# Three norm steps of the last two token tiles, one gate/up set later behind attention

## The chip, the cores and the metric

One Trainium2 chip, all 8 cores. Each core runs the same program on one element of a batch of 8. The metric is device time in microseconds of the slowest core, the median of several executions. A core has five engines with a queue each, worked through in order: TensorE (PE, matmuls), VectorE (DVE), ScalarE (ACT), GpSimd (POOL) and SyncE (SP, here only for issuing DMAs). They meet only at semaphores.

## The reference, cut to what matters

One layer over 2048 latent tokens of width 1024: Fourier mixing beside latent attention, an output projection, a normed and gated residual, then a SwiGLU feed-forward with another normed and gated residual.

```python
y_lat = jnp.concatenate([four_l, attn_l], axis=-1) @ w_out[l]
x = x + gt_m * rms_norm(y_lat, g_post_mix[l])
h2 = modulate(rms_norm(x, g_pre_ffn[l]), sh_f, sc_f)
x = x + gt_f * rms_norm(swiglu(h2, w_gate[l], w_up[l], w_down[l]), g_post_ffn[l])
# swiglu(h, ...) = (silu(h @ w_gate) * (h @ w_up)) @ w_down
```

`rms_norm` needs, for each token, the sum of squares over its 1024 columns, the inverse root of it, and a scaling by that.

## The kernel before, in words

The 2048 tokens are 16 tiles of 128. The projection `y_lat` of tiles 0 to 10 and most of their norm work is done beside attention. What is left of it, tiles 11 to 15, stands behind attention, mixed with the first part of the feed-forward. The order there is a list written out by hand: `sequence()` gives pairs of a kind and a number, and each engine walks the same list and does its share of each entry:

- `("F", n)`, 88 of them: gate/up **set** n, one block of 128 feed-forward channels for 512 tokens. TensorE: eight matmuls into PSUM bank 6, the gate product (line 833), then eight into bank 7, the up product (line 838). ScalarE: `sg` = silu of the gate product (line 981). VectorE: `act` = `sg` times the up product (line 1319).
- `("y", t)`: TensorE projects tile t (line 821). `("Y", t)`: ScalarE squares the projection (line 951), GpSimd makes the inverse root (lines 1435 and 1425) and adds the residual into `p7x` (line 1460), VectorE scales the projection into `p7t` (`yscale`, line 1195).
- `("X", t)`: ScalarE squares the new x of tile t (`xnorm`, line 961), GpSimd makes its inverse root (lines 1446 and 1425). `("S", t)`: VectorE scales x by it into bf16 (`xscale`, line 1201). SyncE then transposes the tile by a DMA into `h2T` (line 1575). `("M", i)` and `("m", i)`: VectorE scales and shifts the transposed group of four tiles i, each in one half of the channels.
- `("L", k)`: GpSimd issues the loads of the gate/up weights of block k (lines 1420 and 1421) when TensorE has done block k-2. `("W", i)`: loads of the down weights. `("Z", t)`: the down projection of tile t, its norm and the output.

Bank 6 and bank 7 are single. So TensorE starts the gate product of set n only when ScalarE has made `sg` of set n-1 (`a_sg`), and the up product of set n only when VectorE has made `act` of set n-1 (`v_act`). VectorE's `act` of set n waits for `sg` of set n and for the up product of set n. `xnorm(t)` waits for the residual of tile t from GpSimd (`g_x1`), `xscale(t)` for its inverse root (`g_x1rs`). On GpSimd's list `("Y", 15)` stands before `("X", 14)`, so the root of tile 14 is made behind the residual of tile 15. Sets 0 to 3 use `h2T0`, sets 4 to 7 `h2T1`; `h2T3`, which holds tiles 12 to 15, is modulated behind set 20 and first read at set 44.

Of the kernel before, what the change touches and what calls it, by code (L numbers as in the profile page):

```python
# [12 lines left out]
S = 2048  # L13
# [38 lines left out]
def sequence():  # L52

    last = {k: max(n for n, x in enumerate(SETS) if x[0] == k) for k in range(12)}
    at = {0: [("y", 12), ("Y", 12), ("X", 11)], 1: [("S", 11), ("M", 1), ("y", 13), ("Y", 13), ("X", 12)],
# [3 lines left out]
    q = [("y", 11), ("a", 15), ("Y", 11)]  # L62
    for n in range(88):
        if n == 44:
            q += [("Z", t) for t in range(8)]
        q.append(("F", n))
        q += [("L", k + 2) for k in range(10) if last[k] == n] + at.get(n, [])
    return q + [("Z", t) for t in range(8, 16)]


SEQ = sequence()


# [1623 lines left out]
```

## Time and profile before

| what | value |
|---|---|
| time of 3 runs | 936.98 us median (935.31 to 938.6) |
| profiled execution, its own time | 935.87 us |
| its span on the slowest core (core 2) | 934.3 us; the eight cores 929.1 to 934.3 us |
| granted TensorE clock, mean of the cores | 0.985 to 0.990 |
| PE busy | 853.7 us, 91% of the span |
| ACT, DVE, POOL busy | 445.0, 330.2 and 187.2 us |
| attention ends, gate/up sets begin | near 451 us and 454.6 us |

The profile shows one execution. "Busy" says how long an engine had work in flight; a span is from the first to the last instruction of a core. In a timeline row the bracket says how long the engine had been idle before the instruction and which instruction released it. The slices of the page show PE at 9 tenths or more from the ninth on; nothing in them shows a gap of a few microseconds, which only a timeline does.

### The profile page before, as it was taken

Reading aid. Unit: us, or ns where it says so; the run is one execution under the profiler, and the core shown is the slowest. Engines: PE = TensorE matmul, PEld = TensorE weight load, DVE = VectorE, ACT = ScalarE, POOL = GpSimd, SP = SyncE. Lnnn points to the kernel's source line nnn. Section 1 sums busy time; section 2 is a strip of 40 time slices with the busy share of each in tenths; the row PEclk is TensorE's granted clock in tenths of the full one; section 3 lists DMA queues with packets and bytes.
Section 4 is the critical chain, followed back from the end, with each engine's and each line's share of the span. In section 5 each row is a group of like instructions: output and inputs, shape, how many; then the busy total and the mean of one; then the engine's idle time right before and its main releaser. Section 6 shows DMA issues by size and latency. Waiting matters only on the chain.

```text
span 934.3 us, 17764 instructions; the slowest of 8 cores (929.1 to 934.3 us)
## 1 busy us (share of the span) xinstructions
PE 853.7 (91%) x6265; PEld 435.0 (47%) x6367; DVE 330.2 (35%) x558; ACT 445.0 (48%) x669; POOL 187.2 (20%) x206
## 2 busy tenths in 40 slices
PE   0767788989999999999999999999999999999997
PEld 0333343555555555555444444444444444444443
DVE  0226767963324455556242332111112221121112
ACT  3057765989999999999532111111112111111111
POOL 3053412000000232323352110012331000000322
PEclk9979999999999999999999999999999999999999
DMA  9993916545633273242997889677231654420232
GB/s 178 197 236 101 226 26 115 106 85 126 101 54 92 49 158 92 83 111 81 143 241 148 135 132 152 89 105 166 90 133 47 90 78 57 64 29 1 91 135 90
DMA packets 71956, 103.53 MB, mean 111 GB/s; under 512 B 20272, under 2 KB 49456, under 8 KB 71744
## 3 DMA queue, kind: packets, MB, share of 16 engines
q0 software_dynamic: 37792, 46.47, 34.3%
q1 hardware_dynamic: 34080, 55.93, 20.3%
q8 instruction: 54, 0.88, 0.4%
q14 instruction: 30, 0.25, 0.1%
HBM read 125.58 MB, written 16.78 MB: 152 GB/s over the span
## 4 chain that ended last, share of the span: by engine, by line
PE 76%; DMA 7%; issue 5%; DVE 5%; ACT 3%; POOL 2%; SPq 1%; DVEq 0%; POOLq 0%; ACTq 0%; another core or an unknown queue 0%
PE ps L853 16%; PE ps L833 15%; PE ps L838 15%; PE ps L662 11%; PE ps L686 6%; PE ps L553 5%; DMA win<-w_in 4%; PE ps L752 3%; DMA h2T<-p7xw 2%; PE ps L721 1%; ACT PT L969 1%; DMA KT<-krs 1%; PE ps L626 1%; ACT PS L969 1%; SPq L1575 1%
## 5 line engine op out<-in xcount | busy, mean ns | idle before, releaser
L969 ACT ACTIVATE PT<-ps 128x1024 bf16<-128x1024 f32 x230 | 228.4, 1037 | 9.5 <-PE ps L662 5.8
L833 PE MATMUL ps<-h2T,wst 128*128 128x512 bf16 x690 | 165.1, 379 | 3.6 <-ACT sg L981 2.9
L662 PE MATMUL ps<-QT,KT 96*128 96x512 bf16 x512 | 163.4, 383 | 3.3 <-ACT PT L969 0.9
L838 PE MATMUL ps<-h2T,wst 128*128 128x512 bf16 x691 | 165.1, 379 | 1.3 <-DVE act L1319 0.6
L981 ACT ACTIVATE sg<-ps 128x512 f32<-128x512 f32 x88 | 52.5, 596 | 231.6 <-PE ps L833 231.6
L853 PE MATMUL ps<-wd,act 128*128 128x512 bf16 x690 | 151.5, 379 | 0.7
L1319 DVE TENSOR_TENSOR act<-sg,ps 128x512 bf16<-128x512 f32 x88 | 60.5, 687 | 218.6 <-PE ps L838 218.2
L686 PEld LDWEIGHTS ps<-Vt,PT 128*128 128x128 bf16 x1840 | 84.8, 97 | 62.9 <-issue 16.7
L833 PEld LDWEIGHTS ps<-h2T,wst 128*128 128x128 bf16 x704 | 68.7, 98 | 86.1 <-issue 3.8
L838 PEld LDWEIGHTS ps<-h2T,wst 128*128 128x128 bf16 x704 | 68.8, 98 | 83.9 <-issue 1.0
L853 PEld LDWEIGHTS ps<-wd,act 128*128 128x128 bf16 x704 | 68.9, 98 | 83.0
L686 PE MATMUL ps<-Vt,PT 128*128 128x65 bf16 x1840 | 93.9, 193 | 7.3 <-issue 3.6
L993 ACT ACTIVATE junk<-ps 128x512 bf16<-128x512 f32 x32 | 19.1, 597 | 133.7 <-PE ps L853 133.7
L553 PE MATMUL ps<-xT,wp 128*128 128x512 bf16 x251 | 62.9, 397 | 13.2 <-DVE wp L1033 4.8
L969 ACT ACTIVATE PS<-ps 128x512 bf16<-128x512 f32 x116 | 71.1, 616 | 2.9 <-PE ps L686 2.7
L1329 DVE SCALAR_TENSOR_TENSOR p7x<-ps,rstd,G 128x1024 f32<-128x1024 f32 x15 | 19.2, 1283 | 128.7 <-POOL rstd L1425 128.7
L662 PEld LDWEIGHTS ps<-QT,KT 96*128 96x128 bf16 x512 | 45.1, 98 | 26.2 <-issue 5.2
L1420 POOL DMA_DIRECT2D wst<-w_gate x12 | 11.3, 943 | 224.2 <-PE ps L838 218.8
L752 PE MATMUL ps<-wout,catT 128*128 128x512 bf16 x148 | 52.5, 379 | 1.5 <-DVE wout L1254 0.7
L553 PEld LDWEIGHTS ps<-xT,wp 128*128 128x128 bf16 x256 | 25.4, 101 | 44.5 <-issue 20.3
L1460 POOL TENSOR_TENSOR p7x<-p7x,p7t 128x1024 f32<-128x1024 f32 x16 | 37.6, 2352 | 30.6 <-DVE p7t L1195 30.6
L1495 POOL TENSOR_TENSOR p7x<-p7x,p7x 128x1024 f32<-128x1024 f32 x15 | 35.2, 2347 | 24.9 <-DVE p7x L1329 24.9
(177 smaller groups left out, 762.5 us busy)
## 6 DMA issues: line engine op xcount, KB each, us to landing
wst<-w_gate POOLq DMA_DIRECT2D x10, 1024.0 KB, 12.4
wst<-w_up POOLq DMA_DIRECT2D x10, 1024.0 KB, 17.5
xst<-x SPq DMA_DIRECT2D x16, 512.0 KB, 9.5
wring<-w_ada POOLq DMA_DIRECT2D x4, 2048.0 KB, 16.7
p7x<-x SPq DMA_DIRECT2D x16, 512.0 KB, 5.2
x1s<-p7x SPq DMA_DIRECT2D x16, 512.0 KB, 3.7
p7x<-x1s SPq DMA_DIRECT2D x16, 512.0 KB, 4.1
out<-p7x SPq DMA_DIRECT2D x15, 512.0 KB, 2.8
```

The costliest lines, as they stand in the source:

```text
L553: m = e.matmul(pb(b, t), lhsT=w[:, kc, c0:c0 + 128], rhs=xT[XT[g]][:, kc, 0:t], start=kc == 0, stop=kc == 7)
L662: s = e.matmul(pb(n % 5), lhsT=k_of(h, n % 18), rhs=QTl[tq][0:96, h, :], start=True, stop=True)
L686: s = e.matmul(psum[:, 5, qt * 65:(qt + 1) * 65], lhsT=pt_of(m)[:, j * 512 + qt * 128:j * 512 + (qt + 1) * 128], rhs=Vt[:, kt, h, 0:65], s ...
L752: return e.matmul(pb(b), lhsT=catT[:, ch, t * 128:(t + 1) * 128], rhs=wout[:, ch, nh * 512:(nh + 1) * 512], start=ch == 0, stop=ch == 7)
L833: m = e.matmul(pb(6), lhsT=wst[k % 2][0][:, kc, fi * 128:(fi + 1) * 128], rhs=h2T[tok // 512][:, kc, :], start=kc == 0, stop=kc == 7)
L838: m = e.matmul(pb(7), lhsT=wst[k % 2][1][:, kc, fi * 128:(fi + 1) * 128], rhs=h2T[tok // 512][:, kc, :], start=kc == 0, stop=kc == 7)
L853: m = e.matmul(pb((n % 2) * 2 + nh), lhsT=act_of(fc)[:, tl * 128:(tl + 1) * 128], rhs=wd_of(fc)[:, nh * 512:(nh + 1) * 512], start=fc == 0 ...
L969: e.activation(out=pt_of(m)[:], in_=psum[:, n0 % 5:n0 % 5 + k, :].rearrange("p a b -> p (a b)"), func=AF.Exp).then_inc(a_exp, 1)
L981: e.activation(out=sg[n % 2][:], in_=pb(6), func=AF.Silu).then_inc(a_sg, 1)
L1319: e.tensor_tensor(out=act_of(fc)[:, tq * 512:(tq + 1) * 512], in0=sg[n % 2][:], in1=pb(7), op=ALU.mult).then_inc(v_act, 1)
L1460: e.tensor_tensor(out=p7x[t % 4][:], in0=p7x[t % 4][:], in1=p7t[t % 2][:], op=ALU.add).then_inc(g_x1, 1)
L1495: e.tensor_tensor(out=p8o[s][:], in0=p8o[s][:], in1=p8x[s][:], op=ALU.add).then_inc(g_zo, 1)
```

## The change

Two lines of the hand-written list. `("S", 14)` and `("X", 15)` stood behind set 4 and now stand behind set 5; `("S", 15)` stood behind set 5 and now stands behind set 6. The entries that TensorE, GpSimd and SyncE act on keep their order among themselves.

```diff
     at = {0: [("y", 12), ("Y", 12), ("X", 11)], 1: [("S", 11), ("M", 1), ("y", 13), ("Y", 13), ("X", 12)],
           2: [("S", 12), ("m", 1), ("y", 14), ("Y", 14), ("X", 13)], 3: [("S", 13), ("y", 15), ("Y", 15), ("X", 14)],
-          4: [("S", 14), ("X", 15)], 5: [("S", 15)],
+          5: [("S", 14), ("X", 15)], 6: [("S", 15)],
```

On ScalarE, behind attention, the order around sets 4 to 7 (`sg0` and `sg1` are the silu outputs of even and odd sets, `p7x2` and `p7x3` the x of tiles 14 and 15, `ssq` their sums of squares):

```order
 L961 ACTIVATE junk7_137,ssq_168<-p7x2_121 128x1024
 L981 ACTIVATE sg0_117<-ps 128x512
+L981 ACTIVATE sg1_118<-ps 128x512
 L961 ACTIVATE junk7_137,ssq_168<-p7x3_122 128x1024
-L981 ACTIVATE sg1_118<-ps 128x512
 L981 ACTIVATE sg0_117<-ps 128x512
 L981 ACTIVATE sg1_118<-ps 128x512
```

The silu of set 5 (`sg1`) stood behind the square of tile 15 and now stands ahead of it; the silu of set 6 stands behind it.

On VectorE at the same place (`p7xs2` and `p7xs3` are the scaled tiles 14 and 15, the first row is `yscale(15)`, the second `act` of set 4):

```order
 L1195 SCALAR_TENSOR_TENSOR p7t1_136<-ps,rstd2_171,G1_151 128x1024
 L1319 TENSOR_TENSOR act0_138<-sg0_117,ps 128x512
+L1319 TENSOR_TENSOR act0_138<-sg1_118,ps 128x512
 L1201 TENSOR_SCALAR p7xs2_125<-p7x2_121,rstd_169 128x1024
-L1319 TENSOR_TENSOR act0_138<-sg1_118,ps 128x512
+L1319 TENSOR_TENSOR act0_138<-sg0_117,ps 128x512
 L1201 TENSOR_SCALAR p7xs3_126<-p7x3_122,rstd_169 128x1024
-L1319 TENSOR_TENSOR act0_138<-sg0_117,ps 128x512
 L1319 TENSOR_TENSOR act0_138<-sg1_118,ps 128x512
 L1319 TENSOR_TENSOR act0_138<-sg0_117,ps 128x512
```

`act` of set 5 stands ahead of the scaling of tile 14, and `act` of set 6 ahead of the scaling of tile 15.

## Rows read from the trace of the kernel before

**Rows 1.** Cores: span of each and its mean granted clock.
```profile
core 2: 934.3 us, clock 0.987
...
core 7: 933.5 us, clock 0.988
```

**Rows 2.** Waits of TensorE, core 2, 480:935: total us, times, longest us.
```profile
PE ps L833 <- ACT sg L981: 2.9, 2, 2.0
PE ps L838 <- DVE act L1319: 0.6, 1, 0.6
```

**Rows 3.** Timeline, TensorE, core 2: start us, us, line, operation, [idle before <-releaser].
```profile
486.76 1.89 PE L833 MATMUL ps<-h2T,wst 128*128 128x512 bf16 x8 [0.89 <-ACT sg L981]
489.23 1.89 PE L838 MATMUL ps<-h2T,wst 128*128 128x512 bf16 x8 [0.58 <-DVE act L1319]
493.08 1.89 PE L833 MATMUL ps<-h2T,wst 128*128 128x512 bf16 x8 [1.96 <-ACT sg L981]
494.80 1.89 PE L838 MATMUL ps<-h2T,wst 128*128 128x512 bf16 x8
...
527.61 1.89 PE L833 MATMUL ps<-h2T,wst 128*128 128x512 bf16 x8
```

**Rows 4.** Timeline, ScalarE, core 2, 486 to 496 us.
```profile
486.04 0.58 ACT L981 ACTIVATE sg<-ps 128x512 f32<-128x512 f32 x1
491.30 1.06 ACT L961 ACTIVATE junk<-p7x 128x1024 bf16<-128x1024 f32 x1 [4.68 <-POOL p7x L1460]
...
492.36 0.58 ACT L981 ACTIVATE sg<-ps 128x512 f32<-128x512 f32 x1
495.06 0.60 ACT L981 ACTIVATE sg<-ps 128x512 f32<-128x512 f32 x1 [2.13 <-PE ps L833]
```

**Rows 5.** Timeline, GpSimd, core 2, 488 to 501 us.
```profile
488.69 2.35 POOL L1460 TENSOR_TENSOR p7x<-p7x,p7t 128x1024 f32<-128x1024 f32 x1 [1.66 <-DVE p7t L1195]
...
500.70 0.95 POOL L1420 DMA_DIRECT2D wst<-w_gate  x1 [7.00 <-PE ps L838]
```

**Rows 6.** Timeline, VectorE, core 2, 488 to 497 us.
```profile
488.41 0.68 DVE L1319 TENSOR_TENSOR act<-sg,ps 128x512 bf16<-128x512 f32 x1
492.19 0.75 DVE L1201 TENSOR_SCALAR p7xs<-p7x,rstd 128x1024 bf16<-128x1024 f32 x1 [3.11 <-POOL rstd L1425]
493.11 0.69 DVE L1319 TENSOR_TENSOR act<-sg,ps 128x512 bf16<-128x512 f32 x1 [0.16 <-ACT sg L981]
493.87 0.75 DVE L1201 TENSOR_SCALAR p7xs<-p7x,rstd 128x1024 bf16<-128x1024 f32 x1
496.80 0.69 DVE L1319 TENSOR_TENSOR act<-sg,ps 128x512 bf16<-128x512 f32 x1 [2.18 <-PE ps L838]
```

**Rows 7.** Timeline, SyncE's queue, core 2, 493 to 498 us.
```profile
493.03 3.24 SPq L1575 DMA_TRANSPOSE h2T<-p7xs  x2
496.50 0.89 SPq L1595 DMA_DIRECT2D p7x<-x1s  x2
```

**Rows 8.** DMA issues, core 2, 480:520: queue, count, KB each, us to landing.
```profile
wd<-w_down POOLq DMA_DIRECT2D x1, 1536.0 KB, 25.7
...
p7x<-x1s SPq DMA_DIRECT2D x2, 512.0 KB, 5.1
...
wst<-w_up POOLq DMA_DIRECT2D x1, 1024.0 KB, 19.0
```

**Rows 9.** Timeline, TensorE, core 7, 490 to 497 us.
```profile
490.50 2.86 PE L833 MATMUL ps<-h2T,wst 128*128 128x512 bf16 x8 [1.96 <-ACT sg L981]
493.15 2.64 PE L838 MATMUL ps<-h2T,wst 128*128 128x512 bf16 x8
495.63 1.89 PE L833 MATMUL ps<-h2T,wst 128*128 128x512 bf16 x8
```

**Rows 10.** Window of core 7: length, busy by engine, PEclk, DMA share, GB/s.
```profile
490.00:495.00 5.00, 4.50 (x14) 1.70 (x15) 1.80 (x3) 0.95 (x2) 0.87 (x2) 0.66 0.60 157
```

**Rows 11.** Waits of TensorE, core 1, 480:500.
```profile
PE ps L833 <- ACT sg L981: 1.6, 1, 1.6
```

## The prediction

> **What bounds the kernel now.** I began with the spans of the cores: the slowest is core 2, 934.3 us, with core 7 at 933.5 close behind, so a gain has to be had on several cores to show in the time [rows 1]. Next, TensorE's waits from 480 us to the end: there are three in all, two of gate products for ScalarE's silu, 2.9 us together, the longer 2.0, and one of an up product for VectorE, 0.6 us [rows 2]. Nothing else holds TensorE in the second half of the program. It is the bound there, and each microsecond taken out of its idle time should move everything behind it, the end too.
>
> The third view is the timeline around those waits, engine by engine. The gate product of set 5 starts at 486.76, its up product at 489.23, the gate product of set 6 only at 493.08, after 1.96 us of idleness that ended with a silu [rows 3]. On ScalarE the silu of set 5 runs at 492.36, right behind the square of tile 15, which started at 491.30 when GpSimd's residual of tile 15 (488.69, 2.35 us) was done; before the square ScalarE sat idle for 4.68 us [rows 4, 5]. So the data of the silu lay ready (gate product from 486.76, 1.89 us, so until 488.65) and ScalarE was free, but its queue held the square in front, which waited for GpSimd. That is the wait of 1.96 us. The other two waits, 0.89 and 0.58 us, end with the silu and the `act` of set 4 [rows 3]; they come from entries that stay where they are.
>
> **The change part by part.** No instruction is added or removed, and only ScalarE and VectorE see another order.
>
> *The square of tile 15 behind the silu of set 5.* The silu starts when its gate product is done, plus what the next one shows: gate product of set 6 done at 493.08 + 1.89 = 494.97, silu at 495.06, 0.09 later [rows 3, 4]. So the silu of set 5 moves from 492.36 to about 488.65 + 0.09 = 488.74 and is done by 489.34. From the start of a silu to the gate product it released took 493.08 - 492.36 = 0.72 us, so TensorE could go on at 489.46. It is then still in the up product of set 5, which started at 489.23; products that run without a wait start 494.80 - 493.08 = 1.72 us apart (over ten sets, from 493.08 to 527.61, 34.53 / 20 = 1.73) [rows 3]. The gate product of set 6 starts at 489.23 + 1.73 = 490.96 in place of 493.08. **Gain: 2.12 us.**
>
> *What is behind the square now.* Its own start doesn't move (491.30, from GpSimd, whose order is the same and whose inputs come from instructions ahead of the moved ones). It occupies ScalarE until 492.36. The silu of set 6, now queued behind it, has its data at 490.96 + 1.89 + 0.09 = 492.94: 0.58 us of slack. If it were late, the first to suffer would be the gate product of set 7, due at 490.96 + 2 x 1.73 = 494.42, while the silu would have released it at 492.94 + 0.72 = 493.66. So the square could be 0.58 + 0.76 = 1.34 us later before TensorE waits. Cost taken: nothing; the up product of set 6 covers it.
>
> *The scaling of tile 14 behind `act` of set 5.* The inverse root reaches VectorE at 492.19 [rows 6]. Before, `act` of set 5 stood behind it. Now it stands ahead and starts 0.11 us after its up product is done (494.80 + 1.89 = 496.69 against 496.80 in set 6 [rows 3, 6]): 489.23 + 1.89 + 0.11 = 491.23, done at 491.92. The up product of set 6 needs it at 490.96 + 1.73 = 492.69: 0.77 us of slack. This half of the change is needed: with the old order on VectorE, `act` of set 5 would start at 492.19 + 0.75 = 492.94, be done at 493.63, and the up product of set 6 would wait about 1 us. The scaling of tile 14 itself starts at 492.19 as before, and its transpose too.
>
> *The scaling of tile 15 behind `act` of set 6.* That `act` starts at 492.69 + 1.89 + 0.11 = 494.69, the scaling at 494.69 + 0.69 = 495.38 in place of 493.87 [rows 6]: 1.5 us later. On SyncE the transpose of tile 15 and the two loads of 512 KB behind it (496.50 [rows 7]) move to about 498. The transposed tile is wanted after set 20, whose gate product starts at 490.96 + 14 x 3.453 = 539.3, some 40 us later. The loads are for the down projection, behind set 43. Cost: nothing.
>
> *Weights.* GpSimd issues block 2 when set 7 is done: 500.70 [rows 5] becomes 498.58, and set 16, which needs it, moves from 527.61 to 525.49, so both ends move alike. The last of the two loads is issued 0.95 us later and landed 19.0 us after that [rows 5, 8], at 500.70 + 0.95 + 19.0 = 520.65 before, with 6.96 us to spare. What is new is that the two loads of SyncE come 0.6 us ahead of it in place of 4.2. They land in 5.1 us [rows 8]. If all of that were added, 1.9 us would be left. Bounds of this term: 0 and, with the down weights that landed 6.7 us after the last gate/up load (25.7 against 19.0) also ahead of it, 5.1 + 6.7 - 6.96 = 4.8 us of wait. I take 0, since the nearest row, SyncE's loads, doesn't reach the slack alone.
>
> *Clock.* On core 7 the same idleness of 1.96 us is followed by gate and up products of set 6 that take 493.15 - 490.50 = 2.65 and 495.63 - 493.15 = 2.48 us in place of 1.73 each, 1.67 us more [rows 9]; the granted clock of that stretch is 0.66 on the mean [rows 10], so part of it at the lower level, 1.2 GHz, and the rest at 2.4 GHz. Core 2 has a stall as long and runs on at 1.73. So of a stall there can be a second price, 0 on core 2 and 1.67 us on core 7. For the slowest core I take 0, by core 2's own rows. The Trainium skill, "TensorE: Matmul & The Clock Gate", part 1, says that the throttled state is the default and that activity releases it, so that idle gaps can bring it back. Core 7's rows agree, core 2's show that a gap of this length needn't. By the rule alone the gain would be 2.12 + 1.67 = 3.8 us where the gap costs clock, by the rows of the slowest core 2.1.
>
> **Sum.** 2.12 us on core 2, span 932.2. Core 7 would gain 3.79 and stand at 929.7. A core with a shorter stall, 1.6 us on core 1 [rows 11], gains less, but no such core is near the slowest. The profiled execution's own time is 935.87, which would become 933.75. It is 1.1 us below the median of the runs shown; against that median, 936.98 - 2.12 = 934.86. I predict 934.8 us, 0.23% less.
>
> **Rivals.**
>
> *The clock is part of it (0.18).* In the executions that set the median, the slowest core is one that loses clock behind the stall, as core 7 did. Then it gains 3.8 us, until the next slowest core takes over: 936.98 - 3.5 = about 933.5. For it: one core of eight in the profiled execution, and a core that loses clock is likelier to be the slowest. Against: core 7 wasn't the slowest even with it.
>
> *The wait only moves (0.12).* The silu of set 6 or the `act` of set 5 comes late on the slower cores. The slack is 1.34 and 0.77 us on core 2. If a dependent step took 1.5 us more than read, half of the gain would go: 936 us. Against it: every duration is from a row, and TensorE's later start of the set is what creates the slack.
>
> *Block 2 late: slower (0.04).* At set 16 TensorE waits for the gate/up weights, because the loads of SyncE and the down weights crowd in. It decides from a delay of 6.96 us of landing, and makes the kernel slower than before from 6.96 + 2.12 = 9.1 us. At the full 11.8 us the wait is 4.8 and the net loss 2.7 us: 939.7 us. Against it: the down weights are issued behind both gate/up loads, as before.
>
> *The order has no effect (0.03).* If the wait was not for the place in the queue but for the gate product itself: 937 us. Against it are 4.68 us of an idle ScalarE with the square as the next in line [rows 4].
>
> **How the numbers follow.** The forecast, 934.8, has 0.63; the rivals 0.18, 0.12, 0.04 and 0.03. What a measurement can tell from no change here is about 0.3%, 2.8 us. The forecast, 2.1 us, lies below that, but the runs before spread by 3.3 us, so a fifth of its chance falls beyond it (0.13), and nearly all of the clock's (0.16): faster 0.29 and, since the clock may help a little in more executions than that, 0.31. Slower by over 0.3%: 0.04, the late block and scatter. Within 0.3%: 0.65. The range goes from the clock rival with some scatter, 932.9, to no gain, 937.0.
>
> **What would show it.** In the profile after, on core 2 or whichever is slowest: TensorE's waits from 480 us on show one gate product released by a silu, about 0.9 us, and one up product by `act`, 0.6, and no third; the gate product of set 6 starts 1.73 us after the up product of set 5; a silu stands about 3 us ahead of the square of the last tile; VectorE does two `act` between `yscale(15)` and the scaling of tile 14; no gate product of set 16 waits. On no core does the granted clock fall near 490 us. I would be wrong if the up product of set 6 or the gate product of set 7 shows a new wait, if set 16 waits for a DMA, or if the spans before 480 us differ so much from one execution to the next that 2 us don't come through to the slowest core.

## The result, and the profile after

The changed kernel takes 934.63 us (median of 20 runs) against 937.0 for the kernel before (20 runs): a ratio of 0.9977, 95% interval 0.9967 to 0.9986. By the ratio that is 2.2 us less, clear of zero and below the 0.3% that the prediction's chances went by. A second comparison in a later job gave 0.9981 (0.9967 to 0.9995). The ratios and intervals leave out the executions in which a whole die ran at a lower clock; the two medians do not, and so lie 2.4 us apart.

The profiled execution took 934.85 us. First TensorE's waits, from 480 us to the end, on its slowest core, core 7 (columns: total us, times, longest us):

```profile
PE ps L838 <- DVE act L1319: 0.5, 1, 0.5
```

Where [rows 2] had three waits on the slowest core, one is left. The two for silus are gone, and with them the 1.96 us ahead of set 6. Five of the eight cores show no wait at all there. The timeline of TensorE, core 7 (start us, us, line, operation, idle before):

```profile
486.13 1.89 PE L838 MATMUL ps<-h2T,wst 128*128 128x512 bf16 x8
487.92 1.89 PE L833 MATMUL ps<-h2T,wst 128*128 128x512 bf16 x8
490.31 1.89 PE L838 MATMUL ps<-h2T,wst 128*128 128x512 bf16 x8 [0.51 <-DVE act L1319]
492.04 1.89 PE L833 MATMUL ps<-h2T,wst 128*128 128x512 bf16 x8
493.76 1.89 PE L838 MATMUL ps<-h2T,wst 128*128 128x512 bf16 x8
```

The gate product of set 6 follows the up product of set 5 after 492.04 - 490.31 = 1.73 us; in [rows 3] it took 3.85. ScalarE of the same core:

```profile
489.91 0.60 ACT L981 ACTIVATE sg<-ps 128x512 f32<-128x512 f32 x1 [2.13 <-PE ps L833]
492.38 1.06 ACT L961 ACTIVATE junk<-p7x 128x1024 bf16<-128x1024 f32 x1 [1.88 <-POOL p7x L1460]
...
494.02 0.60 ACT L981 ACTIVATE sg<-ps 128x512 f32<-128x512 f32 x1 [0.49 <-PE ps L833]
```

The silu of set 5 now runs 2.47 us ahead of the square of tile 15. The square still waits for GpSimd, but the idle time before the next silu ends with a gate product and not with the square: the queue holds up nothing. VectorE:

```profile
492.31 0.69 DVE L1319 TENSOR_TENSOR act<-sg,ps 128x512 bf16<-128x512 f32 x1 [2.14 <-PE ps L838]
493.27 0.75 DVE L1201 TENSOR_SCALAR p7xs<-p7x,rstd 128x1024 bf16<-128x1024 f32 x1 [0.27 <-POOL rstd L1425]
495.76 0.69 DVE L1319 TENSOR_TENSOR act<-sg,ps 128x512 bf16<-128x512 f32 x1 [1.74 <-PE ps L838]
496.37 0.75 DVE L1201 TENSOR_SCALAR p7xs<-p7x,rstd 128x1024 bf16<-128x1024 f32 x1
```

`act` of set 5 is done at 493.00, 0.76 us before the up product of set 6, which waits for it, starts (493.76). And the queues that the moves push later, SyncE's loads and the weights that GpSimd loads for block 2:

```profile
498.95 0.87 SPq L1595 DMA_DIRECT2D p7x<-x1s  x2
499.66 0.95 POOL L1420 DMA_DIRECT2D wst<-w_gate  x1 [4.89 <-PE ps L838]
```

From 480 to 525 us the landing times on this core are:

```profile
p7x<-x1s SPq DMA_DIRECT2D x2, 512.0 KB, 5.9
...
wst<-w_up POOLq DMA_DIRECT2D x1, 1024.0 KB, 20.1
```

The second weight load, issued at 499.66 + 0.95 = 500.61, took 20.1 us where [rows 8] had 19.0. SyncE's loads now run beside it; how much of the 1.1 us is theirs isn't shown, as this landing took 15.8 to 19.0 us on the cores of before already. It lands at 520.7, and set 16 begins near 526.6.

**Why two single executions don't show it.** The times of the two profiled executions differ by only 1.0 us (935.87 and 934.85). The slowest core reached its first gate product at different times, core 2 of before:

```profile
454.63 1.89 PE L833 MATMUL ps<-h2T,wst 128*128 128x512 bf16 x8
```

and core 7 of the changed kernel:

```profile
456.77 1.89 PE L833 MATMUL ps<-h2T,wst 128*128 128x512 bf16 x8
```

From there to the end of the span it was 934.3 - 454.6 = 479.7 us before and 933.3 - 456.8 = 476.5 after. Of these 3.2 us, 0.9 are the wait for the silu of set 4 that core 2 of before had and core 7 here hasn't, and 2.1 are the wait ahead of set 6. The start of this stage varies by more than the effect, so I read every experiment by one stretch of TensorE's timeline on each core: from the start of the gate product of set 4 to that of set 8. Without waits it is 4 x 3.453 = 13.81 us; 13.87 or 13.88 means a delay of 0.07 us in set 4, too short to show as a wait. In us:

| kernel | mean of 8 cores | least | most |
|---|---|---|---|
| before | 16.71 | 15.59 | 18.55 |
| changed | 14.14 | 13.87 | 14.77 |
| changed, again | 13.88 | 13.87 | 13.88 |
| square alone moved | 14.78 | 14.47 | 15.39 |
| scalings alone moved | 16.55 | 15.59 | 17.96 |
| square and scaling of tile 15 one set later still | 14.08 | 13.87 | 15.24 |
| square one set earlier than before | 21.74 | 21.12 | 22.46 |
| norm steps of tiles 14 and 15 later (two jobs) | 13.81 | 13.81 | 13.82 |
| modulation of tiles 4 to 7 later | 13.88 | 13.87 | 13.88 |

### The profile page after: what moved, and what is told of

Read it like the earlier page. It is cut to its first block, busy times and chain, and to the rows that moved or that the text cites. A ratio compares the mean times of both kernels' runs of the same rounds, so it can differ in the third digit from the quotient of the medians.

```text
span 933.3 us, 17866 instructions; the slowest of 8 cores (924.5 to 933.3 us)
## 1 busy us (share of the span) xinstructions
PE 861.8 (92%) x6367; PEld 434.6 (47%) x6367; DVE 329.8 (35%) x558; ACT 445.3 (48%) x669; POOL 187.0 (20%) x206
## 4 chain that ended last, share of the span: by engine, by line
PE 79%; DMA 7%; DVE 5%; issue 4%; POOL 2%; ACT 2%; SPq 1%; DVEq 0%; POOLq 0%; ACTq 0%
PE ps L853 16%; PE ps L838 15%; PE ps L833 15%; PE ps L662 11%; PE ps L686 7%; PE ps L553 5%; DMA win<-w_in 4%; PE ps L752 3%; DMA h2T<-p7xw 2%; PE ps L721 1%; PE ps L745 1%; DMA QT<-Rq 1%; PE ps L620 1%; ACT junk L875 1%; POOL Rq L1405 1%
## 5 line engine op out<-in xcount | busy, mean ns | idle before, releaser
L553 PE MATMUL ps<-xT,wp 128*128 128x512 bf16 x256 | 67.5, 417 | 12.6 <-DVE wp L1033 4.7
L752 PE MATMUL ps<-wout,catT 128*128 128x512 bf16 x176 | 61.5, 379 | 0.9 <-DVE wout L1254 0.7
```

The source lines that it names most:

```text
L553: m = e.matmul(pb(b, t), lhsT=w[:, kc, c0:c0 + 128], rhs=xT[XT[g]][:, kc, 0:t], start=kc == 0, stop=kc == 7)
L752: return e.matmul(pb(b), lhsT=catT[:, ch, t * 128:(t + 1) * 128], rhs=wout[:, ch, nh * 512:(nh + 1) * 512], start=ch == 0, stop=ch == 7)
```

## The experiments

The theory: the silu of set 5 stood on ScalarE behind a square that waited for GpSimd, and that place, not the amount of work, cost the time. The main rivals: VectorE's order is what counts, or the clock that a gap costs is part of the gain. Each edit below is shown against the changed kernel.

**The changed kernel again.** No edit.

> The changed kernel again, beside the three below. Theory (the silu of set 5 stood behind a square that waited for GpSimd; its removal gives 2.1 us): 0.23% faster than before, 0.9977. Rival (the clock is part of the gain): at times 3 to 4 us, ratio near 0.996. In the trace no core shows a gate product of set 6 released by a silu, and none a granted clock below 1.00 between 480 and 505 us.

Measured: ratio 0.9981 (0.9967 to 0.9995), no wait for a silu on any core, none for `act` either, granted clock 1.00 in each 5 us window from 480 to 505 us on all cores. So the wait of set 5 that the first trace had on three cores isn't part of the kernel's order: it comes and goes. The clock rival's 0.996 lies outside the interval.

**Only the square.** ScalarE as in the changed kernel, VectorE as before:

```diff
-          5: [("S", 14), ("X", 15)], 6: [("S", 15)],
+          4: [("S", 14)], 5: [("X", 15), ("S", 15)],
```

> Only the square of tile 15 moves behind the silu of set 5; VectorE keeps the order of before, scaling of tile 14 ahead of act of set 5. Theory: the gate product of set 6 comes 2.1 us earlier, but act of set 5 is done only about 493.6 us (on a core timed like core 2 of before) and the up product of set 6 waits 1.0 to 1.1 us; net 1.0 us faster than before, about 936.0, ratio 0.999. Rival (the move on ScalarE is all of the gain): no new wait, 934.8, ratio 0.9977.

Measured: ratio 0.9987 (0.9972 to 1.0002). VectorE and TensorE of core 0:

```profile
491.72 0.75 DVE L1201 TENSOR_SCALAR p7xs<-p7x,rstd 128x1024 bf16<-128x1024 f32 x1 [3.10 <-POOL rstd L1425]
492.39 0.68 DVE L1319 TENSOR_TENSOR act<-sg,ps 128x512 bf16<-128x512 f32 x1
```

```profile
490.49 1.89 PE L833 MATMUL ps<-h2T,wst 128*128 128x512 bf16 x8
493.22 1.89 PE L838 MATMUL ps<-h2T,wst 128*128 128x512 bf16 x8 [0.84 <-DVE act L1319]
```

The gate product of set 6 is on time, and its up product is late: 2.73 us behind it in place of 1.73, since `act` of set 5 stands behind the scaling that waits for GpSimd. All eight cores have this wait, 0.4 to 0.9 us of idleness. The predicted delay of 1.0 to 1.1 is met on three cores (1.00 us, cores 0, 3 and 6); on the others it is 0.6 to 0.8. So both halves of the change are needed, and the rival that ScalarE's move is all of it falls. It falls by the trace: the interval of the time holds 0.999 and 0.9977 alike.

**Only the scalings.** VectorE as in the changed kernel, ScalarE as before:

```diff
-          5: [("S", 14), ("X", 15)], 6: [("S", 15)],
+          4: [("X", 15)], 5: [("S", 14)], 6: [("S", 15)],
```

> Only the two scalings on VectorE move, the square of tile 15 stays ahead of the silu of set 5. Theory: the gate product of set 6 still waits 1.6 to 2.0 us for that silu on all cores, time as before, ratio 1.000. Rival (the gain is from VectorE's order): 0.998. Rival (clock): one or more of the eight cores again shows gate and up products of set 6 at 2.5 us in place of 1.73 behind the wait.

Measured: ratio 1.0007 (0.9996 to 1.0019), the wait of 1.6 or 2.0 us on all eight cores. So VectorE's order alone gives nothing: 16.55 us of the stretch against 16.71. This run also shows what the clock does. TensorE of core 4:

```profile
493.01 3.15 PE L833 MATMUL ps<-h2T,wst 128*128 128x512 bf16 x8 [1.96 <-ACT sg L981]
495.95 2.36 PE L838 MATMUL ps<-h2T,wst 128*128 128x512 bf16 x8
498.14 1.89 PE L833 MATMUL ps<-h2T,wst 128*128 128x512 bf16 x8
```

and its windows (length, busy time of each engine, granted clock, DMA share, GB/s):

```profile
490.00:495.00 5.00, 3.04 (x11) 1.08 (x10) 1.35 (x2) 1.63 (x3) 2.45 (x5) 0.85 0.26 105
495.00:500.00 5.00, 5.00 (x20) 2.12 (x19) 1.35 (x2) 0.60 (x1) 0.00 (x0) 0.81 0.23 52
```

Set 6 takes 498.14 - 493.01 = 5.13 us in place of 3.45: after the gap TensorE ran for a while at its lower level, 1.2 GHz, of which 0.85 and 0.81 are means over windows. Cores 1 and 2 show the same 5.13 and 5.14. With core 7 of before [rows 9] these are 4 of 16 cores, all with a gap near 2.0 us (1.9 to 2.0, 10 cores); none of the 6 cores with a gap of 1.6 lost clock. The price, 1.7 us, was the same each time.

**The square one set later still.**

```diff
-          5: [("S", 14), ("X", 15)], 6: [("S", 15)],
+          5: [("S", 14)], 6: [("X", 15)], 7: [("S", 15)],
```

> The square of tile 15 stands one set later still than in the changed kernel (behind set 6, its scaling behind set 7), the scaling of tile 14 stays behind set 5. Theory: the square already has slack at its place in the changed kernel (its end 0.6 us ahead of the next gate product's end), so nothing is left to gain and nothing is needed of tile 15 before set 20: from the gate product of set 4 to that of set 8 13.9 us on a core without the wait of set 5, 14.4 to 14.8 us with it, as the changed kernel; ratio 0.998. Rival (part of the wait was only moved to the silu of set 6): 13.8 on all cores and a ratio of 0.997. Rival (the later loads of SyncE crowd in on the weights of block 2): a wait of set 16, and from the gate product of set 8 to that of set 16 over 27.6 us.

Measured: ratio 0.9967 (0.9952 to 0.9981), an interval that holds the changed kernel's 0.9977 and 0.9981. The stretch is 14.08 us on the mean against 14.14 and 13.88, and from the gate product of set 8 to that of set 16 it takes 27.63 us on all cores: no wait for weights. So nothing more is to be had from tile 15, and its slack is real. The time alone couldn't have told this; it would have fitted the rival's 0.997 better, and the trace shows that rival's 13.8 on none of the cores.

**The square one set earlier than before.** The opposite direction. Against the kernel before, only the square of tile 15 moves:

```diff
-          ... 3: [("S", 13), ("y", 15), ("Y", 15), ("X", 14)],
-          5: [("S", 14), ("X", 15)], 6: [("S", 15)],
+          ... 3: [("S", 13), ("y", 15), ("Y", 15), ("X", 14), ("X", 15)],
+          4: [("S", 14)], 5: [("S", 15)],
```

> The opposite way from before: the square of tile 15 one set earlier, ahead of the silu of set 4, the scaling of tile 14 behind set 4 and that of tile 15 behind set 5 as before. Theory: the gate product of set 5 now waits for the residual of tile 15, one gap of 3.4 to 5.5 us in place of the gap of 1.6 to 2.0 us ahead of set 6; from the gate product of set 4 to that of set 8 19.0 to 21.2 us in place of 15.6 to 17.7 (where the clock stays); 3.5 us slower than before, ratio 1.0037. If the clock is a second price of a gap, a longer gap meets it on more cores than the 4 of 16 seen with the order of before on ScalarE: gate or up products at 2.5 us on most cores, 1.7 us more, ratio 1.0055. Rival (the place on ScalarE doesn't decide): as before.

Measured: ratio 1.0043 (1.0026 to 1.0059), the stretch 21.1 to 22.5 us. TensorE of core 6:

```profile
485.13 1.89 PE L838 MATMUL ps<-h2T,wst 128*128 128x512 bf16 x8
493.42 3.57 PE L833 MATMUL ps<-h2T,wst 128*128 128x512 bf16 x8 [6.40 <-ACT sg L981]
496.79 2.34 PE L838 MATMUL ps<-h2T,wst 128*128 128x512 bf16 x8
498.96 1.89 PE L833 MATMUL ps<-h2T,wst 128*128 128x512 bf16 x8
```

The gaps are 5.1 to 6.5 us. I had written 3.4 to 5.5. Its lower end, 3.4, was the growth of the stretch and not the gap, and three cores lie above its upper end (5.9, 6.4 and 6.5). The clock fell on all eight cores behind it, and set 5 took 4.8 to 6.4 us from gate product to gate product in place of 3.45, so the price was 1.3 to 2.9 us. Without that price the stretch is 19.0 to 20.4 us, inside the 19.0 to 21.2 worked out. The place on ScalarE decides, with both signs. One position costs 0.43% one way and gives 0.23% the other; of the 5.0 us by which the stretch grew on the mean of the cores, about 2.0 are clock (2.2 here, 0.2 before).

**The same for the waits that are left.** From the changed kernel on:

```diff
-          ... 3: [("S", 13), ("y", 15), ("Y", 15), ("X", 14)],
-          5: [("S", 14), ("X", 15)], 6: [("S", 15)],
+          ... 3: [("S", 13), ("y", 15)],
+          4: [("Y", 15), ("X", 14)], 5: [("S", 14)], 6: [("X", 15)], 7: [("S", 15)],
```

> From the changed kernel on, the same done for the waits that are left (silu and act of set 4): the square of the projection and the scaling of tile 15 and the square of tile 14 stand behind set 4, the square of tile 15 behind set 6, its scaling behind set 7. Theory: no wait of TensorE is left between 480 us and the end; against the changed kernel 0.5 us on a core that had only the up product's wait, 1.5 us on one that had both; about 933.7 us, ratio to before 0.9965. Rival (the wait only moves on, to set 5 or 6, since the chain of tile 15 starts later): as the changed kernel, 934.7, with a wait of about 0.5 us in set 5 or 6.

Measured: ratio 0.9974 (0.9960 to 0.9989), no wait of TensorE on any core, 13.81 us on all eight. ScalarE of core 2:

```profile
482.35 0.60 ACT L981 ACTIVATE sg<-ps 128x512 f32<-128x512 f32 x1 [5.35 <-PE ps L833]
482.84 1.02 ACT L951 ACTIVATE junk<-ps 128x1024 bf16<-128x1024 f32 x1
...
484.15 1.06 ACT L961 ACTIVATE junk<-p7x 128x1024 bf16<-128x1024 f32 x1 [0.20 <-ACT junk L951]
```

The silu of set 4 is first and both squares run behind it. The wait didn't move on to set 5 or 6, so that rival falls; the stretch has no idle time left to win. In a second job beside the next experiment:

> The version in which the norm steps of tiles 14 and 15 stand later, again, beside the one above on the same chip: 13.8 us from the gate product of set 4 to that of set 8 on every core, also on those with late transposes; ratio to before 0.997. The two versions can't be told apart by time.

The trace was the same (13.81 or 13.82 us on all cores, also on core 2, where the modulation of tiles 4 to 7 began 16.9 us after the first gate product). The time gave 0.9999 (0.9977 to 1.0021): the 0.997 that was expected is missed, and this job alone doesn't tell the kernel from the one before. The two intervals overlap, the second is wide. So whether it beats the changed kernel in time isn't settled: at most 0.3 us is at stake on the mean of the cores, far below what these comparisons resolve.

**Where the waits of set 5 come from.** VectorE modulates tiles 4 to 7 ahead of the scaling of the projection of tile 13. On some cores it waited there for their transposes. Core 2 of the kernel above, where the norm steps are late enough to absorb it:

```profile
469.97 1.38 DVE L1210 TENSOR_SCALAR h2T<-h2T,Acol,modc 128x512 bf16<-128x512 bf16 x4 [1.89 <-DMA h2T<-p7xw]
471.27 1.28 DVE L1195 SCALAR_TENSOR_TENSOR p7t<-ps,rstd,G 128x1024 f32<-128x1024 f32 x1
```

The edit, on the changed kernel:

```diff
-    1: [("S", 11), ("M", 1), ("y", 13), ("Y", 13), ("X", 12)],
-    2: [("S", 12), ("m", 1), ("y", 14), ...
+    1: [("S", 11), ("y", 13), ("Y", 13), ("X", 12)],
+    2: [("M", 1), ("m", 1), ("S", 12), ("y", 14), ...
```

> The changed kernel with the modulation of tiles 4 to 7 (both halves) moved from behind sets 1 and 2 to behind set 2 alone, ahead of the scaling of tile 12. What is to be told apart: where the waits that are left (an up product of set 5 for act of set 4, 0.3 to 0.6 us on some cores, a gate product of set 5 on fewer) come from. So far they stood on all 10 cores, and only on them, on which the modulation of tiles 4 to 7 began 16.6 us or more after the first gate product, held up by their transposes, among those kernels that keep the scaling of tile 15 ahead of act of set 4. Theory: the late transposes delay the scaling of the projection of tile 13, queued behind the modulation, and through GpSimd everything of tiles 13 to 15; with the modulation behind that scaling no core shows a wait of set 5, whatever the DMAs do, and the stretch from the gate product of set 4 to that of set 8 is 13.8 to 13.9 us on all. Rival (the chain of squares, roots and residuals alone is too long for the place of tile 15): the same waits on the cores with late transposes. Time as the changed kernel or 0.3 us less, ratio 0.997 to 0.998.

The counts of that text are off: with the square alone and the square one set later still taken in, twelve cores had the wait and not ten, and "only them" is too strong, since two further cores, with the modulation at 16.6 and 17.0 us, had none. Measured: no wait of set 5 on any core, 13.87 or 13.88 us everywhere, ratio 0.9982 (0.9970 to 0.9993). Some transposes again took long to land; of core 2 the landing times:

```profile
DMA to landing us min/median/max: 2.7/5.3/17.2
```

In the kernel before, the longest was 17.1 on core 2, which had the waits. What counts is when the transpose lands that the modulation waits for. It landed 17.1 us after the first gate product on core 1 of this run, as late as on the cores of before that had the waits, and 16.5 us on cores 2 and 4; there was no wait. That fits the theory that the modulation's place carries the lateness on. But only one core was clearly late. "The changed kernel, again" has the same 13.88 us with the modulation in its old place, on cores where that transpose landed at 14.2 to 15.8 us, so it didn't put the old place to the test.

The same lateness goes with the size of the main wait. Over the 16 cores that keep the square ahead of the silu of set 5 (the kernel before and the scalings alone), the wait ahead of set 6 was 1.6 us on the six where the modulation began by 15.5 us after the first gate product, 1.9 on one at 15.9, and 2.0 on the nine from 16.0 on. The 2.12 us of the prediction are thus the term of a core where that modulation came late.

## Why the prediction was right, and where it missed

- **The wait and its cause: right.** The silu stood behind the square; the three edits that move only one of the halves, or the square the other way, moved the wait as worked out. The row that tells it is in [rows 4]: ScalarE idle for 4.68 us, for the last 2.65 of them (491.30 - 488.65) with the gate product ready. The Trainium skill, "TensorE: Matmul & The Clock Gate", part 1, says that ScalarE and VectorE work their queues strictly in order while TensorE may pull weight loads forward. By that rule both halves of the change are needed, which the run with the square alone shows: 1.0 us lost again on core 0.
- **The term of 2.12 us: right.** From the up product of set 5 to the gate product of set 6 it took 3.85 us on core 2 of before and 1.73 on core 7 after. Averaged over the cores of before, the delay ahead of set 6 was 2.0 us: 2.1 on five, 2.0 on one and 1.7 on two.
- **Slacks: right.** Square to next silu 0.49 us idle against 0.58 worked out; the difference is the short read of the sum that follows the square (0.19 us), which the working left out. `act` of set 5 against the up product 0.76 against 0.77. The scaling of tile 15 starts 496.37 - 489.78 = 6.59 us behind the start of its residual, where it was 493.87 - 488.69 = 5.18 [rows 5, 6]: 1.4 later, 1.5 predicted. The residual on GpSimd, core 7 after:

```profile
489.78 2.35 POOL L1460 TENSOR_TENSOR p7x<-p7x,p7t 128x1024 f32<-128x1024 f32 x1 [1.66 <-DVE p7t L1195]
```

- **Weights of block 2: no wait, as forecast.** The landing took 1.1 us more than on core 2 of before, of the 5.1 allowed for, and about 5.9 us are to spare.
- **What stays: missed.** "About 0.9 us" for a silu and "0.6" for `act` of set 5 were to stay. The first is nowhere in the two traces of the changed kernel, the second on 3 of 16 cores. I took the waits of one core in one execution for a property of the order. They come and go with how late DMA transposes land: on all twelve cores that had them, the modulation of tiles 4 to 7 began 16.6 us or more after the first gate product. They don't come from the change either: the place of those entries is unchanged, and the experiment with the square of tile 15 one set later still has both on core 2 (0.5 and 0.6 us).
- **The clock: a rival that was part of the truth.** I gave it 0 in the sum, from core 2. The experiments show 1.7 us on 4 of 10 cores with a gap near 2.0 us. On the mean of the eight cores of before it is 1.7 / 8 = 0.2 us of the 2.57 by which the stretch shrank (16.71 - 14.14); 2.0 are the wait and some 0.35 the waits of set 5 that were absent by chance. What it gives to the median of the slowest core can't be read from two traces; the interval of the time reaches to 3.1 us less, so it leaves room for some 1.0 us.
- **The number: in part luck.** 934.8 was forecast and 934.63 measured. The interval is 1.8 us wide, and two parts that the sum left out, the clock and the waits of set 5, were in the traces. Agreement to 0.2 us is more than the working can claim.
- **The clock by the rule and by the rows.** The Trainium skill, "TensorE: Matmul & The Clock Gate", part 1, says that the throttled state is the default and that activity releases it. The rows agree with the direction, gap first and 1.2 GHz after. A gap of 1.96 us did it on core 7 of before, and one of the same length on core 2 didn't.

## What to carry to other kernels

When the bound engine waits for a short instruction, look at what stands in front of that instruction in its own queue and at how long its engine had been idle: if the data was ready and the engine idle, moving an entry can be the whole repair, as long as what is moved has slack at its new place. Follow the edit through every engine that walks the same list; here the half on ScalarE alone would have given back up to half its gain on VectorE. And read a 0.2% effect in the stretch that the edit touches, core by core, over more than one execution, before believing any wait that only one trace shows.

## What was not expected of the hardware

After a gap of about 2.0 us TensorE's granted clock fell on 4 of 10 cores, each time for 1.7 us more of set 6. Three of the four had no other wait near it; core 7 of before had one of 0.6 us in set 5. Gaps of 1.6 us did so on 0 of 6 cores, gaps of 5.1 to 6.5 us on 8 of 8, for 1.3 to 2.9 us.

The first gate product started anywhere from 450.6 to 461.2 us on the cores of one execution of the changed kernel (the second trace), and the spans follow it: 926.5 us on that core 0 and 937.1 on core 3. Some 10 us between cores thus arise before the stage that the change touches, over four times its effect. Where they arise wasn't studied here.
